# The recurrence's order of tiles: the sample's tokens between prompt tiles 2 and 3, in an encoder layer on one core

**Profiler page.** How to read it: one execution, slowest core, us unless ns; L and a number is a source line. 1 busy time by engine, 2 the same in 40 slices (tenths; PEclk the granted TensorE clock), 3 DMA queues, 4 the chain that set the end, 5 groups by cost and what they waited for, 6 DMA issues and landing times.

```text
span 1077.2 us, 21813 instructions
## 1 busy us (share of the span) xinstructions
PE 1011.2 (94%) x8886; PEld 951.6 (88%) x8886; DVE 489.2 (45%) x873; ACT 276.4 (26%) x780; POOL 486.7 (45%) x327
## 2 busy tenths in 40 slices
PE   4999999999889998999999898999999999999995
PEld 4999999977668787788799888999999999999994
DVE  5566799377666555645246154233233333200003
ACT  4223444344523133232211253101010101011011
POOL 3555566432214214132167512655555555666561
PEclk8999999999989999999899999999999999999998
DMA  7222323422113110003313711323232323233222
GB/s 246 75 80 79 98 63 81 127 92 72 51 42 85 32 32 32 32 31 115 108 45 105 214 40 40 97 78 97 78 97 78 97 78 97 71 91 89 79 83 84
DMA packets 137580, 89.15 MB, mean 83 GB/s; under 512 B 5242, under 2 KB 129504, under 8 KB 137504
## 3 DMA queue, kind: packets, MB, share of 16 engines
q1 hardware_dynamic: 128356, 70.42, 23.1%
q10 hardware_dynamic: 9148, 17.65, 4.6%
HBM read 78.86 MB, written 9.19 MB: 82 GB/s over the span
## 4 chain that ended last, share of the span: by engine, by line
PE 78%; DVE 11%; ACT 3%; DMA 2%; POOL 2%; issue 2%; ACTq 0%; DVEq 0%; POOLq 0%
PE dense L934 63%; PE side L996 3%; DMA w_raw<-in_w_o 2%; PE side L860 1%; PE side L850 1%; DVE early L1606 1%; PE side L886 1%; POOL w_lo L683 1%; PE side L916 1%; PE side L1116 1%; PE side L1039 1%; DVE amax L1590 1%; PE side L840 1%; DVE gt L1711 1%; DVE AR L1778 1%
## 5 line engine op out<-in xcount | busy, mean ns | idle before, releaser
L680 POOL TENSOR_SCALAR w_hi<-w_raw 128x1024 fp32r<-128x1024 f32 x120 | 130.0, 1083 | 455.1 <-PE dense L934 431.9
L934 PE MATMUL dense<-h_hi,w_hi 128*128 128x272 f32 (+1 forms) x1392 | 304.5, 296 | 6.9 <-DVE h_lo L1526 5.2
L683 POOL TENSOR_TENSOR w_lo<-w_raw,w_hi 128x1024 fp32r<-128x1024 f32 x120 | 293.5, 2445 | 10.0
L934 PE MATMUL dense<-h_hi,w_lo 128*128 128x272 f32 (+1 forms) x1392 | 295.8, 290 | 0.0
L934 PE MATMUL dense<-h_lo,w_hi 128*128 128x272 f32 (+1 forms) x1392 | 294.7, 289 | 0.0
L934 PEld LDWEIGHTS dense<-h_hi,w_hi 128*128 128x128 f32 x1392 | 222.3, 190 | 17.8 <-issue 6.6
L934 PEld LDWEIGHTS dense<-h_lo,w_hi 128*128 128x128 f32 x1392 | 223.0, 190 | 0.0
L934 PEld LDWEIGHTS dense<-h_hi,w_lo 128*128 128x128 f32 x1392 | 221.9, 191 | 0.0
L934 PE MATMUL dense<-S,w_hi 128*128 128x272 f32 (+2 forms) x736 | 125.2, 291 | 3.5 <-POOL w_lo L683 3.5
L934 PEld LDWEIGHTS dense<-S,w_hi 128*128 128x128 f32 x736 | 105.5, 190 | 3.9 <-issue 3.8
L934 PE MATMUL dense<-S,w_lo 128*128 128x272 f32 (+2 forms) x368 | 78.1, 290 | 0.0
(11 more groups left out here) (257 smaller groups left out, 1356.1 us busy)
## 6 DMA issues: line engine op xcount, KB each, us to landing
w_raw<-in_w_ffn_in SPq DMA_DIRECT2D x44, 512.0 KB, 3.7
w_raw<-in_w_in SPq DMA_DIRECT2D x43, 512.0 KB, 3.9
w_raw<-in_w_ffn_out SPq DMA_DIRECT2D x16, 448.0 KB, 3.6
gates<-gst ACTq DMA_DIRECT2D x16, 272.0 KB, 2.0
w_raw<-in_w_o SPq DMA_DIRECT2D x8, 512.0 KB, 3.7
w_raw<-in_w_ffn_out SPq DMA_DIRECT2D x8, 512.0 KB, 3.7
mb<-gates ACTq DMA_DIRECT2D x1, 2176.0 KB, 10.9
ga<-gates ACTq DMA_DIRECT2D x1, 2176.0 KB, 9.8
```

What stands on the lines that cost most here:

```text
L680: nc.gpsimd.tensor_scalar(hi, w_raw[:, slot, :], 1.0, 0.0, ALU.mult, ALU.add).then_inc(hi_split, 1)
L683: nc.gpsimd.tensor_tensor(lo, w_raw[:, slot, :], hi.bitcast(F32), ALU.subtract).then_inc(w_split, 1)
L934: ins = pe.matmul(acc[:, bk, 0:tn], w, r[:, t0:t0 + tn], start=first and n == 0, stop=final and n == 2)
```

**Starting point.**

- median of 3 runs: 1079.45 us (1078.14 to 1083.62)
- the profiled execution's own time: 1079.12 us
- its span: 1077.2 us
- TensorE matmul busy: 1011.2 us (94%)
- VectorE busy: 489.2 us (45%)
- ScalarE busy: 276.4 us (26%)
- GpSimd busy: 486.7 us (45%)
- granted TensorE clock, mean: 0.975

**Reference program.**

```python
def step(s, inp):
    r_t, d_t, k_t, v_t, kk_t, b_t = inp
    sa = jnp.einsum('bhvk,bhk->bhv', s, -kk_t)
    s = (s * d_t[:, :, None, :] + sa[..., None] * b_t[:, :, None, :]
         + v_t[..., None] * k_t[:, :, None, :])
    return s, jnp.einsum('bhvk,bhk->bhv', s, r_t)
...
y = _head_layernorm(y, ln_w, ln_b) + bonus.reshape(bsz, t, A_WIDTH).astype(jnp.float32)
return (y * g.astype(jnp.float32)).astype(c.dtype), s_fin.astype(s0.dtype), c[:, -1:]
...
g_a, g_b = jnp.split(jax.nn.sigmoid(g_in + p['b_gate']), 2, axis=-1)
mix = g_a * (y_a @ p['w_out_a']) + g_b * (o @ p['w_out_b'])
x = x + _rmsnorm(mix @ p['w_o'], p['norm_mix_post'])
```

**Change tried.** The order of the tiles in the recurrence becomes 0, 1, 2, sample, 3. Semaphore targets that counted tiles count turns instead. The state matrix `mbd` gets a third slot, so that the sample's state does not overwrite the prompt's between tiles 2 and 3; `pv_rows` moves into `dtmp`. `init` is placed before the woven rows of the sample's turn, the load of the gate tensor behind them. The number of fillers at each turn is unchanged. Left out of the diff at "..." are hunks that each replace `2 * t + g + 1` by `2 * TURN[t] + g + 1`.

```diff
--- before.py
+++ after.py
@@ -140,6 +140,8 @@
 
 
 BY_TOKENS = -2
+ORDER = [0, 1, 2, SAMPLE, 3]
+TURN = {t: n for n, t in enumerate(ORDER)}
 
 
 def nblocks(t):
@@ -270,19 +272,22 @@
     for t in range(NT):
         s += [("ofin", t)] + filler(1)
     s += weave([[("init0",)]] + first[-3:], [filler(1) for _ in range(3)])
-    for t in range(NT):
-        head = t < SAMPLE
-        s += (both("sb0", t + 1) if head else []) + both("tok", t) + both("sk", t) + (both("xi", t + 1) if head else [])
-        s += filler(1) + both("sb1", t) + both("gv", t) + both("wu", t) + filler(t == SAMPLE) + both("e", t) + filler(1)
-        if t < SAMPLE:
-            s += weave(invert_rows(t + 1), state_rows(t), post_rows(t - 1) if t else [], [filler(1) for _ in range(5)])
+    for turn, t in enumerate(ORDER):
+        prev, after = ORDER[turn - 1:turn], ORDER[turn + 1:turn + 2]
+        s += sum([both("sb0", u) for u in after], []) + both("tok", t) + both("sk", t) + sum([both("xi", u) for u in after], [])
+        s += filler(1) + both("sb1", t) + both("gv", t) + both("wu", t) + filler(not after) + both("e", t) + filler(1)
+        if t == SAMPLE:
+            s += [("init",)]
+        posts = [r for u in prev for r in post_rows(u)]
+        if after:
+            s += weave(invert_rows(after[0]), state_rows(t), posts, [filler(1) for _ in range(5)])
         else:
-            s += weave(post_rows(t - 1), state_rows(t), [filler(1) for _ in range(4)])
+            s += weave(posts, state_rows(t), [filler(1) for _ in range(4)])
         if t >= SAMPLE - 1:
             s += [("final", t, g) for g in range(2)]
-        if t == SAMPLE - 1:
-            s += [("init",)]
-    for r in post_rows(SAMPLE):
+        if t == SAMPLE:
+            s += [("gates",)]
+    for r in post_rows(ORDER[-1]):
         s += filler(1) + r
     s += filler(len(fill))
     s += [dense("outA", i) for i in range(8)]
@@ -397,7 +402,6 @@
 
 
     cst = sb("cst", [P, K_N], at=phase2)
-    pv_rows = sb("pv_rows", [PV_N, P], at=phase2)
     oka = sb("oka", [P, CT], at=phase2)
     wa2 = sb("wa2", [P, AW], at=phase2)
     g2a = sb("g2a", [P, AW], at=phase2)
@@ -412,6 +416,7 @@
     y_lo = sb("y_lo", [P, CT, J + 1], F32R, at=phase2)
     sb("c_rest", [P, NC - 2 * CT, J + 1], at=phase2)
     dtmp = sb("dtmp", [P, J], at=phase2)
+    pv_rows = dtmp[0:PV_N, 0:P]
 
     h_hi = sb("h_hi", [P, KT, TOK], F32R, at=region)
     h_lo = sb("h_lo", [P, KT, TOK], F32R, at=region)
@@ -477,7 +482,7 @@
     tok = sb("tok", [P, 2, 3, 4, 64], at=inner)
     ebd = sb("ebd", [P, 2, 2, 2, P], at=inner)
     qT = sb("qT", [P, 2, 2, P], at=inner)
-    mbd = sb("mbd", [P, 2, 2, 2, P], at=inner)
+    mbd = sb("mbd", [P, 2, 3, 2, P], at=inner)
     inner.close()
     region.close()
     phase2.close()
...
@@ -883,7 +888,7 @@
             landed(pe, ("w", "e", t, g), f"e{ch}")
             state_landed(pe, t, ch, g)
             for c in range(2):
-                ins = pe.matmul(b[:, c * P:(c + 1) * P], ebd[:, g, ch, c, :], mbd[:, g, ch, c, :], start=False, stop=True,
+                ins = pe.matmul(b[:, c * P:(c + 1) * P], ebd[:, g, ch, c, :], mbd[:, g, 2 if t == SAMPLE else ch, c, :], start=False, stop=True,
                                 skip_group_check=True)
             close(ins, step, "c")
         elif st == "q":
@@ -913,7 +918,7 @@
             for ch, ln in chunks(t):
                 state_landed(pe, t, ch, g)
                 for c in range(2):
-                    ins = pe.matmul(b[:, c * n + 64 * ch:c * n + 64 * ch + ln], mbd[:, g, ch, c, :],
+                    ins = pe.matmul(b[:, c * n + 64 * ch:c * n + 64 * ch + ln], mbd[:, g, 2 if t == SAMPLE else ch, c, :],
                                     qT[:, g, c, 64 * ch:64 * ch + ln], start=False, stop=True, skip_group_check=True)
             close(ins, step, "y")
@@ -1004,7 +1009,7 @@
             elif k == "params":
                 pe.wait_ge(s_["cst_loaded"], 16)
                 pe.wait_ge(s_["small_loaded"], 16 * N_SMALL)
-                transposes(step, "pv", [(0, pv_rows[:, :])])
+                transposes(step, "pv", [(0, pv_rows)])
             elif k == "normB":
                 t = step[1]
                 n = TILES[t][1]
...
@@ -1307,7 +1312,7 @@
                 act.wait_ge(s_["rw_gm"], c + 1)
                 A(f_act(t0, t0, ACT.Exp))
                 A.mark(f_act(t2, t2, ACT.Exp, scale=-1.0), s_["rw_e2"], "rw_e2")
-            elif k == "init":
+            elif k == "gates":
                 for m in range(2):
                     act.wait_ge(gate_stored[m], 16 * KT)
                 act.dma_start(ga[:, :, :], gates[KT:2 * KT].rearrange("i p t -> p i t")).then_inc(s_["ga_loaded"], 16)
...
@@ -1681,7 +1686,7 @@
             elif k == "init":
                 b = full_bank(dve, step, "s")
                 bv = b[:, 0:512].rearrange("p (g c k) -> p g c k", g=2, c=2)
-                drain(vec.tensor_copy(mbd[:, :, 0, :, :], bv), step, "s")
+                drain(vec.tensor_copy(mbd[:, :, 2, :, :], bv), step, "s")
             elif k == "w":
                 _, st, t, g = step
                 n, j0 = TILES[t][1], first(t)
...
```

More of the change, by code:

```diff
@@ L742, in _ @@
                 n, j0 = TILES[t][1], first(t)
-                pool.wait_ge(s_["y_rs"], 2 * t + g + 1)
+                pool.wait_ge(s_["y_rs"], 2 * TURN[t] + g + 1)
                 y, rs = (AR[:, 2 * g:2 * g + 2, u, j0:j0 + n] for u in (1, 0))
@@ L808, in wkv_pe @@
             if lv < 0:
-                pe.wait_ge(s_["xp_init"], 2 * t + g + 1)
+                pe.wait_ge(s_["xp_init"], 2 * TURN[t] + g + 1)
             else:
@@ L1113, in _ @@
                 else:
-                    pe.wait_ge(s_["y_sq"], 2 * t + g + 1)
+                    pe.wait_ge(s_["y_sq"], 2 * TURN[t] + g + 1)
                 b = open_bank(pe, step, "m")
@@ L1380, in _ @@
                 t0, n = TILES[t]
-                act.wait_ge(s_["y_gated"], 2 * t + g + 1)
+                act.wait_ge(s_["y_gated"], 2 * TURN[t] + g + 1)
                 b = bank(("yfin", t, g), "g")
@@ L1695, in _ @@
                 elif st == "xi":
-                    dve.wait_ge(s_["xb_init"], 2 * t + g + 1)
+                    dve.wait_ge(s_["xb_init"], 2 * TURN[t] + g + 1)
                     V.mark(vec.transpose(xp[0:n, g, :], xb[0:n, g, :]), s_["xp_init"], "xp_init")
@@ L1783, in _ @@
                 y = AR[:, 2 * g:2 * g + 2, 1, j0:j0 + n]
-                dve.wait_ge(s_["y_aff"], 2 * t + g + 1)
+                dve.wait_ge(s_["y_aff"], 2 * TURN[t] + g + 1)
                 b = full_bank(dve, step, "g")
@@ L1790, in _ @@
                 t0, n = TILES[t]
-                dve.wait_ge(s_["y_hi_done"], 2 * t + g + 1)
+                dve.wait_ge(s_["y_hi_done"], 2 * TURN[t] + g + 1)
                 b = bank(("yfin", t, g), "g")
```

**After the run.** The edit cost 0.51% of the run time.

Before 1078.35 us, after 1084.12 us (medians of 20 runs each); the ratio is 1.0051, 95% interval 1.0038 to 1.0064. The kernel became slower, by 5.8 us between the medians and 5.5 us by the ratio. The profiled execution took 1084.8 us with a span of 1082.7 us (before 1079.12 and 1077.2). TensorE is busy for 1011.2 us in both. Busy time holds the work and what a low clock adds to it, so in these two executions the whole 5.5 us are added idle time of TensorE, 71.5 us where it was 66.0, and low clock costs about as much in one as in the other.

The account below looks back on a forecast made before the run. The prediction took TensorE to bound the recurrence and summed +1.5 us (middle), +3.6 us (end) and +0.5 us (clock) to +5.6 us on 1079.45, so 1085.0 us, range 1080.0 to 1090.0.

Parts of the forecast that it names:

- The end of the recurrence: Before outA: tile 3's post-processing outlasts the sample's with unchanged fillers, so about 3.6 us becomes a TensorE wait.
- The two lengths that it names: From the start of the reciprocals: 8.2 us to the end of y_lo for a full tile, 4.4 us to outA for the sample.
- The middle: Turn 2 gains about 2 us, the sample's turn loses 3 to 4, hand-over stays near 2.4 idle; together about 1.5 lost.
- The clock: TensorE's granted clock: turn 2's drop may be regained, another behind the longer wait at outA is likely; +0.5 us net.
- the hand-over's low clock: Behind the idle hand-over TensorE was granted 0.81 of full speed over 27 us, about 5 us of work.
- the forecast's strongest way to the other side: Turn 2 and hand-over become denser, both clock drops shrink, about 5 us returns and cancels the tail: 1080 us; same 0.45, faster 0.04.

**Why the prediction was right, and which term was not.**

The change works the sample's 32 tokens before prompt tile 3 instead of after it. Three stages of it are spoken of here: turn 2 (tile 2's state, now beside the sample's inversion), the sample's turn (its state, now beside tile 3's inversion), and the hand-over to the last turn, where a state is stored. Behind the last turn stands outA, the first dense block that needs y of all tokens; fillers are pieces of other dense blocks, the only work held back for the end.

**The end of the recurrence: right, and it is the main cause.** The forecast was that tile 3's post-processing, on 128 tokens and last in front of outA, takes 3.6 us longer than the sample's on 32, and that nearly all of it becomes a wait of TensorE since the number of fillers is unchanged. The two lengths that it names, 8.2 and 4.4 us, differ by 3.8, but they don't end at the same point: one at the end of `y_lo`, the other at outA's start. Both taken to outA's start it is 8.0 us after and 4.4 before, so the 3.6 is right. Of it 2.4 us lie in the two reciprocals (3.36 us instead of 0.96), the rest in the GpSimd and VectorE steps behind them. The wait grew from 0.31 to 3.93 us, by 3.6 us. That it is the cause was shown from both sides. In the changed kernel, with the last tile's reciprocals and GpSimd steps on 32 tokens and the other 96 left unnormalised, the median fell from 1084.12 to 1079.41 us, 0.08% above the kernel before (interval -0.09 to +0.24%). In the kernel before, with the sample's made as long as a tile's, the wait became 3.39 us and the time rose by 0.30% (0.11 to 0.49%), 3.2 us by the ratio. So the end is worth 3 to 5 us of the measured 5.5.

**The middle: right in its parts.** The forecast had turn 2 give 2 us of gaps back, the sample's turn open 3 to 4 us, and the hand-over keep its 2.4 us. Measured by stretches: 2.0 us back, 3.7 us idle, 2.44 us. All waits of TensorE in the stages, without that of outA, rose from 6.1 to 8.0 us, 1.9 us where the sum had 1.5. One named cause in it is the 3.36 us of tile 2's reciprocals, in front of which the inversion's steps can't pass on VectorE; with them on 32 tokens the wait of 1.61 us behind them was gone, and the kernel took 1082.15 us, 2.0 us less between medians whose intervals overlap. The Trainium skill, "VectorE: DVE Perf Modes", section "First, the fixed hardware budget", says that the reciprocal is an iterative divide with a repeat count of 8. The trace agrees in kind: a reciprocal of 128x256 took about 1.7 us, a product of two operands of that shape 0.43 us, so four times as long.

**The clock: the net was about right, by luck; the places were not.** The term in the sum was +0.5 us net: turn 2's low clock regained, a new one behind the wait at outA. No size was given for the new one. Both came, but two larger items were left out. Stretch by stretch, (1 - granted clock) x length in the profiled executions: turn 2 had 1.8 us and has none; the 27 us behind the hand-over had 5.1 us and have none; the sample's turn has 3.4 us, and the stretch from 466 to 490 us just before it 1.7 us, where none were. So 6.9 us went and 5.1 us came in front of outA. Behind its wait 1.7 us are new, and the stretch behind the later wait for weights, which both kernels have, took 1.0 us longer at a low clock. The forecast kept the hand-over's low clock and gave the sample's turn none. Each of these two steps was wrong by about 5 us, and they cancelled. The hand-over's idle time was forecast rightly and is the same 2.4 us, but the clock behind it was 0.81 before and 1.00 after. The Trainium skill, "TensorE: Matmul & The Clock Gate", section "HAM oscillation — how this bites in real kernels", tells of waits between groups of matmuls that let the clock fall, so that the group behind them starts slow. The trace agrees at outA, where 3.93 us of waiting were followed by a granted clock of 0.66 over 5 us; the hand-over after shows that 2.4 us of idle time in 8 need not bring it.

**What it adds up to.** TensorE's idle time grew by 5.5 us from one profiled execution to the other: 3.6 us at outA and 1.9 us in the middle. Its busy time, in which low clock is contained, is 2.4 us less in front of outA's start, 2.3 us more behind it, and 1011.2 us in all in both. Over all executions (32 before, 20 after) the mean granted clock was 0.9776 and 0.9767; (1 - granted clock) x span is 24.1 and 25.3 us, a difference of 1.2 us with a standard error of 1.0. So the clock's net is between nothing and about 1 us, and isn't clear of noise.

**Why the middle costs about nothing in the end.** Its waits grew by 1.9 us and TensorE's busy time there fell by 2.4 us with the low clocks that went. This was the forecast's strongest way to the other side, that the clock drops of turn 2 and of the hand-over shrink, which would cancel the end. Both went whole, 6.9 us by the clock. Without the 5.1 us of low clock that came in and before the sample's turn they would have cancelled nearly all of the loss, by this estimate. So the kernel came out slower, as forecast, partly because of a drop that the forecast didn't name.

**The size.** 1085.0 us was forecast, 1084.12 measured. The forecast added 5.6 us to 1079.45, a median of 3 runs; the median of 20 is 1078.35, which makes up the 0.9 us. The rise itself was 5.5 us by the ratio and 5.8 between the medians.

**Low clock behind outA comes with the wait.** Six kernels were profiled, one execution each, and all have the same work from outA's start on. Where TensorE waited under 1 us in front of it (the kernel before, the changed kernel with a short end, the one with three fillers moved to the end) it was then busy for 489.8, 489.0 and 488.5 us; where it waited 3.39 to 3.95 us (the changed kernel, the one with tile 2's reciprocals shortened, the old order with a long end) for 492.1, 490.4 and 494.3 us.

**Open.** Whether the longer low clock behind the later wait for weights (0.81 and 0.51 over 5 us each) belongs to the change was not settled. With tile 2's reciprocals shortened the wait at outA was as long, 3.95 us, and the clock in this place stayed at 1.00, so it doesn't follow each time. Nor was the difference told apart between the wait that the lengthened end made in the old order (3.1 us more) and in the new one (3.6 us more). A cost of the middle of up to 2.6 us lies within the interval of the kernel with the short end.

**What to carry to other kernels.**

When a stage of small dependent steps feeds a dense block that needs all of it, what counts is the length of the last item's chain from its last matmul to its last vector result, against the independent work still held back for that time: putting a four times larger item last cost 3.6 us of waiting here although no work was added. Read that chain on every engine it crosses, and add the low clock behind any new wait. Before fillers are moved to cover it, look at what their completion triggers: with three of them moved to the end the wait was covered, but a 2 MB load came later and a small store queued behind it, so that the kernel took 1086.68 us instead of 1084.12.

**What the runs showed of the hardware.**

A store of 64 KB from ScalarE's queue, issued 3 us behind a load of 2176 KB from the same queue, held its waiter for 7.9 us; issued with that load long done, 1.8 us. The Trainium skill, "DMA: Bandwidth & Descriptors", section "Queues, rings and completion order", says that each of the two hardware queues takes its descriptors in ring order on each DMA engine. The trace agrees with a small transfer waiting for a large one ahead of it in its queue; that another queue would have been quicker, or how much the weight load of 512 KB under way beside it added, wasn't tried.

The granted clock at the same code differed between executions. In two profiles of the old order, whose code is the same up to the end of the recurrence, it was 0.81 and 0.68 over the 27 us behind the hand-over, with the same idle time in front of it. In two of the new order it was 0.88 and 0.94 over 28 us of the sample's turn and 1.00 and 0.80 over the 8 us of the hand-over, with TensorE busy for 114.4 and 114.5 us from 440 us to outA. Behind the hand-over it was 1.00 over 27 us in both, with 2.4 us idle in front of it as in the old order. A drop of the clock is worth 1.7 to 5 us here, as much as a wait that one would go after or more, and can't be foretold in either direction from the idle time alone.
